# S5 state projection of the earlier tokens: one pass over a chunk at a time, or over four chunks at once

## Chip, cores and metric

The kernel runs on the 8 cores of one Trainium2 chip, as one launch. The metric is the device time in microseconds of the slowest core.

## The reference, cut to what matters

The layer mixes a diagonal complex state-space part (S5) and a gating part, then an MLP, over 8192 tokens of width 2048. Only the S5 part matters here:

```python
def s5_mixer(u, a_re, a_im, b_re, b_im, c_re, c_im, d, log_dt, glu_w, glu_b):
    ...
    dt = jnp.exp(log_dt.astype(jnp.float32))[:, None]
    a_bar = jnp.exp(lam * dt)                        # 64 groups x 64 states, complex
    b_bar = ((a_bar - 1.0) / lam)[..., None] * b_mat
    bu = jnp.einsum('bsgh,gph->bsgp', uf.astype(jnp.complex64), b_bar)
    a_seq = jnp.broadcast_to(a_bar, bu.shape)
    _, states = lax.associative_scan(_scan_combine, (a_seq, bu), axis=1)
    y = jnp.einsum('bsgp,ghp->bsgh', states, c_mat).real + d.astype(jnp.float32) * uf
```

with `u` the first 1024 columns of `rmsnorm(x) @ w_in`. The scan runs over all tokens, so the state at the first token of a core depends on every token before it.

## The kernel before, in words

Each core owns 1024 tokens and computes the layer for them. The state that enters its tokens it computes itself, without talking to the others: it walks over 8 shards of 1024 tokens (`for sh in range(8)`), seven earlier ones (zeros where there are none) and its own. This walk is the stage that the change touches. All engines run one instruction list each, in program order, written out by `P.op`; a wait is put in front of an instruction wherever one of its buffers (`Buf`) was last written or read by another engine, and also where its own engine wrote what it reads.

A shard goes like this:

- ScalarE squares the 16 slices of the shard's activations (`sqb`, 128x1024 each). TensorE sums them with 128 small matmuls (8 chunks x 16 slices, one column each), ScalarE takes the root, VectorE the reciprocal: `rc`, one factor for each token.
- For each of 8 chunks of 128 tokens: 32 matmuls of 512 columns project the chunk onto the 1024 S5 channels, into the two halves (two banks) of `PA[:, 0:1024]`. ScalarE writes them out, scaled by `rc`, as bf16 into `zt` (two buffers). The same two banks of `PA` take the next chunk, so the next chunk's matmuls wait for this write. In program order `vprime` of the chunk before stands behind them.
- `vprime(sh, c)`: 64 matmuls with 32 columns each, one for each of 32 pairs of groups and real or imaginary part, weigh the chunk's tokens with the powers of a (`Em3`) into all four banks of `PB`. Then, for each half of the pairs: ScalarE copies 1024 columns of `PB` to `Vb` (bf16, two buffers), and VectorE for real and imaginary part multiplies `Vb` by the input matrix (`BbmR`, `BbmI`, 128x1024) into `tVs`, and sums it to 16 columns of `ylall`.
- After the 8 chunks VectorE combines `ylall` into the running state `H0` (complex products with the powers in `AW`), or for the own shard into the chunk states `hl`.

GpSimd starts the loads of the next shard (`load_prev`, 16 DMAs of 256 KB of bf16) into the other of two buffers once the shard that lay there is done. After the walk there is a barrier, and then the rest of the layer, which the change doesn't touch.

The calls that set the order of the work around the change are these (in the loop over shards):

```python
            for c in range(8):
                ...  # 32 projection matmuls into PA[:, 0:1024], then the write to zt
                if c > 0:
                    vprime(sh, c - 1)
            vprime(sh, 7)
```

Of the kernel before, what the change touches and what calls it, by code (L numbers as in the profile page):

```python
# [7 lines left out]
F32 = mybir.dt.float32  # L8
# [130 lines left out]
def build(mode, stage=None):  # L139
# [31 lines left out]
    with stack:  # L171
        P = Prog(nc, stack)

        def tap(name, ap, shape, dt, bufs):
            if stage != name:
                return False
            dd = nc.dram_tensor("dbg", list(shape), dt, kind="ExternalOutput").ap()
            P.barrier()
            tok = P.op("sp", lambda e: e.dma_start(out=dd, in_=ap), reads=list(bufs), dma=True)
            P._wait("sp", tok)  # L180
            with nc.Block() as block:
                P.emit(block)
            return True
# [4 lines left out]
        def A(off_kb, nelem, dt=BF16):  # L188
            esz = 2 if dt == BF16 else 4
            a = arena[:, int(off_kb * 512): int(off_kb * 512) + nelem * esz // 2]  # L190
            return a if dt == BF16 else a.bitcast(dt)

        def sb(name, shape, dt):
            return stack.enter_context(nc.sbuf_tensor("t_" + name, list(shape), dt))
# [275 lines left out]
        for k in range(16):  # L470
            P.op("dve", lambda e, k=k: e.tensor_scalar(out=Wssm[:, k, :], in0=Wssm[:, k, :], scalar1=g_mix[:, k:k + 1], scalar2=None, op0=ALU.mult),
                 reads=[b_Wssm, b_cols], writes=[b_Wssm])
        AW = A(86, 512, F32).rearrange("p (c r a) -> p c r a", c=8, r=2); b_AW = Buf("AW")
        P.op("dve", lambda e: e.tensor_copy(out=AW[:, 7, :, :], in_=a127[:, :, :]), reads=[b_a], writes=[b_AW])
        for c in range(6, -1, -1):
            cmul("dve", AW[:, c, 0, :], AW[:, c, 1, :], a128r, a128i, AW[:, c + 1, 0, :], AW[:, c + 1, 1, :], sm[:, 0, 0, :], sm[:, 0, 1, :],
# [1 line left out]
        xb = [A(128 + 32 * i, 16 * 1024).rearrange("p (k t) -> p k t", k=16) for i in range(2)]  # L478
        b_xb = [[Buf("xb%d_%d" % (i, k)) for k in range(16)] for i in range(2)]
        sqb = A(96, 16 * 1024).rearrange("p (k t) -> p k t", k=16); b_sqb = [Buf("sqb%d" % k) for k in range(16)]  # L480
        zt = [A(80 + 2 * i, 1024) for i in range(2)]; b_zt = [Buf("zt0"), Buf("zt1")]
        tVs = [A(84, 1024), A(72, 1024)]; b_tVs = [Buf("tV0"), Buf("tV1")]
        Vb = [A(92, 1024), A(94, 1024)]; b_Vb = [Buf("Vb0"), Buf("Vb1")]
        cmt = A(88, 4 * 256, F32).rearrange("p (j c a) -> p j c a", j=4, c=8); b_cmt = Buf("cmt")
        ylall = sb("ylall", [128, 8, 2, 32], F32); b_ylall = Buf("ylall")
        rc = sb("rc", [128, 8], F32); b_rc = Buf("rc")
# [7 lines left out]
                P.op("pool", lambda e, k=k: e.dma_start(out=xb[i][:, k, :], in_=xTp_d[sh][k * 128:(k + 1) * 128, :]),  # L494
                     writes=[b_xb[i][k]], dma=True)

        def vprime(sh, c):
            zi = c % 2
            for j in range(64):
                pr = j // 2  # L500
                P.op("pe", lambda e, j=j, pr=pr, zi=zi: e.matmul(PB[:, 32 * j:32 * j + 32], lhsT=Em3[:, j, :], rhs=zt[zi][:, 32 * pr:32 * pr + 32],
                                                               start=True, stop=True), reads=[b_Em, b_zt[zi]], writes=[bPB[j // 16]])
            for hq in range(2):
                rb = [bPB[2 * hq], bPB[2 * hq + 1]]
                asl = slice(16 * hq, 16 * hq + 16)
                vb, bvb = Vb[hq], b_Vb[hq]
                P.op("act", lambda e: e.activation(out=vb, in_=PB[:, 1024 * hq:1024 * hq + 1024], func=AF.Copy), reads=rb, writes=[bvb])
                vb4 = vb.rearrange("p (a r c) -> p a r c", a=16, r=2)
                for ri, Bm in enumerate((BbmR, BbmI)):
                    tv, btv = tVs[ri], b_tVs[ri]  # L510
                    tv4 = tv.rearrange("p (a r c) -> p a r c", a=16, r=2)
                    P.op("dve", lambda e: e.tensor_tensor(out=tv4, in0=vb4, in1=Bm[:, asl, :, :], op=ALU.mult),
                         reads=[bvb, b_Bbm], writes=[btv])
                    P.op("dve", lambda e: e.tensor_reduce(out=ylall[:, c, ri, asl], in_=tv4, axis=AX.XY, op=ALU.add),
                         reads=[btv], writes=[b_ylall])

        xh = A(128, 16 * 512, F32).rearrange("p (k t) -> p k t", k=16)
        load_prev(0)
        for sh in range(8):
            own = (sh == 7)  # L520
            xs, b_xs = xb[sh % 2], b_xb[sh % 2]
            if own:
                for k in range(16):
                    P.op("sp", lambda e, k=k: e.dma_start(out=xh[:, k, :], in_=xT_d[k * 128:(k + 1) * 128, 0:512]),
                         writes=[b_x0[k], b_xb[0][k]], dma=True)
            for k in range(16):
                P.op("act", lambda e, k=k: e.activation(out=sqb[:, k, :], in_=xs[:, k, :], func=AF.Square), reads=[b_xs[k]], writes=[b_sqb[k]])
            if sh + 1 < 8:
                load_prev(sh + 1)
            for c in range(8):  # L530
                for k in range(16):
                    P.op("pe", lambda e, k=k, c=c: e.matmul(PA[:, 1024 + c:1024 + c + 1], lhsT=sqb[:, k, 128 * c:128 * c + 128], rhs=ones_col,
                                                          start=(k == 0), stop=(k == 15)), reads=[b_sqb[k], b_ones], writes=[bPA[2]])
            P.op("act", lambda e: e.activation(out=rc[:], in_=PA[:, 1024:1032], func=AF.Sqrt, scale=1.0 / D, bias=eps_c[:]),
                 reads=[bPA[2], b_eps], writes=[b_rc])
            P.op("dve", lambda e: e.reciprocal(out=rc[:], in_=rc[:]), reads=[b_rc], writes=[b_rc])
            for c in range(8):
                zi = c % 2
                for h in range(2):
                    for k in range(16):  # L540
                        P.op("pe", lambda e, k=k, h=h, c=c: e.matmul(
                            PA[:, 512 * h:512 * h + 512], lhsT=xs[:, k, 128 * c:128 * c + 128], rhs=Wssm[:, k, 512 * h:512 * h + 512],
                            start=(k == 0), stop=(k == 15)), reads=[b_xs[k], b_Wssm], writes=[bPA[h]])
                P.op("act", lambda e, zi=zi, c=c: e.activation(out=zt[zi], in_=PA[:, 0:1024], func=AF.Identity, scale=rc[:, c:c + 1]),
                     reads=[bPA[0], bPA[1], b_rc], writes=[b_zt[zi]])
                if own and c == 0 and tap("zt0", zt[0], [128, 1024], BF16, [b_zt[0]]):
                    return nc
                if own and c == 0 and tap("rc", rc[:], [128, 8], F32, [b_rc]):
                    return nc
                if c > 0:  # L550
                    vprime(sh, c - 1)
            vprime(sh, 7)
            if own:
                P.barrier()
                P.op("dve", lambda e: e.memset(hl[:, 0, :, :], 0.0), writes=[b_hl])
                for c in range(8):
                    cmul("dve", sm[:, 2, 0, :], sm[:, 2, 1, :], a127r, a127i, ylall[:, c, 0, :], ylall[:, c, 1, :], sm[:, 0, 0, :], sm[:, 0, 1, :],
                         [b_a, b_ylall], [b_sm])
                    cmul("dve", sm[:, 3, 0, :], sm[:, 3, 1, :], a128r, a128i, hl[:, c, 0, :], hl[:, c, 1, :], sm[:, 1, 0, :], sm[:, 1, 1, :],
                         [b_a, b_hl], [b_sm])  # L560
                    P.op("dve", lambda e, c=c: e.tensor_tensor(out=hl[:, c + 1, :, :], in0=sm[:, 2, :, :], in1=sm[:, 3, :, :], op=ALU.add),
                         reads=[b_sm], writes=[b_hl])
            else:
                cmul("dve", cmt[:, 0, :, :], cmt[:, 1, :, :], AW[:, :, 0, :], AW[:, :, 1, :], ylall[:, :, 0, :], ylall[:, :, 1, :],
                     cmt[:, 2, :, :], cmt[:, 3, :, :], [b_AW, b_ylall], [b_cmt])
                P.op("dve", lambda e: e.tensor_reduce(out=sm[:, 4, 0, :], in_=cmt[:, 0, :, :].rearrange("p c a -> p a c"), axis=AX.X, op=ALU.add),
                     reads=[b_cmt], writes=[b_sm])
                P.op("dve", lambda e: e.tensor_reduce(out=sm[:, 4, 1, :], in_=cmt[:, 1, :, :].rearrange("p c a -> p a c"), axis=AX.X, op=ALU.add),
                     reads=[b_cmt], writes=[b_sm])
                cmul("dve", sm[:, 2, 0, :], sm[:, 2, 1, :], a1024r, a1024i, H0[:, 0, :], H0[:, 1, :], sm[:, 0, 0, :], sm[:, 0, 1, :],  # L570
                     [b_apw, b_H0], [b_sm])
                P.op("dve", lambda e: e.tensor_tensor(out=H0[:], in0=sm[:, 2, :, :], in1=sm[:, 4, :, :], op=ALU.add),
                     reads=[b_sm], writes=[b_H0])
        P.barrier()
        for hf in range(2):
# [421 lines left out]
```

How the kernel before makes its waits and increments, by code:

```python
    def _wait(self, eng, tok):  # L69
        k = (eng, tok.key)
        if self.waited.get(k, 0) >= tok.val:
            return
        self.waited[k] = tok.val
        sem, val = tok.sem, tok.val
        self.ops[eng].append(lambda e: e.wait_ge(sem, val))
# [8 lines left out]
    def op(self, eng, fn, reads=(), writes=(), dma=False):  # L84
# [14 lines left out]
            self._wait(eng, t)  # L99
        if dma:
            tgt = writes[0] if writes else reads[0]
            if tgt.dsem is None:
                self.nd += 1
                tgt.dsem = ("d%d" % self.nd, self.stack.enter_context(self.nc.semaphore("ds%d" % self.nd)))
            key, sem = tgt.dsem
            self.dsems[key] = sem
            self.dcnt[key] = self.dcnt.get(key, 0) + 16
            tok = Tok(key, sem, self.dcnt[key], "dma")
            self.ops[eng].append(lambda e: fn(e).then_inc(sem, 16))
        else:
            self.ecnt[eng] += 1
            sem = self.esem[eng]
            tok = Tok(eng, sem, self.ecnt[eng], eng)
            self.ops[eng].append(lambda e: fn(e).then_inc(sem, 1))
        for b in reads:
            b.r[tok.key] = tok
        for b in writes:
```

## Time and profile before

| what | value |
|---|---|
| time, median of 2 runs | 3123.21 us (3112.37 to 3134.05) |
| the profiled execution | 3144.24 us, span of its slowest core (core 5) 3142.7 us |
| spans of the other cores in it | 3089.2 to 3135.4 us |
| TensorE busy | 2163.5 us (69% of the span), 15936 matmuls |
| VectorE busy | 1222.7 us (39%) |
| ScalarE busy | 724.6 us (23%) |
| the walk over the shards on core 5 | from 250.18 us (first projection matmul) to 1016.66 us (last sum on VectorE) |

Times in the profile are microseconds from the start of the span of core 5. "Busy" is the time in which an engine has an instruction in work; a matmul's end is modelled, and matmuls overlap. An arrow in brackets names what ended the idle time in front of a row. A row "x32" is a run of 32 instructions of one kind, with the time from the first's start to the last's end.

### The profile page before, as it was taken

The page shows a single profiled execution, that of the slowest core. Times are in us where ns is not written, and L with a number is a line of the kernel's source. Part 1 is how long each engine was busy: PE and PEld are TensorE (multiplying, and loading weights), DVE is VectorE, ACT ScalarE, POOL GpSimd, SP SyncE. Part 2 cuts the span into 40 slices and gives each one's busy share as a digit, 9 for nine tenths or more (in the row PEclk, how much of TensorE's full clock was granted, in tenths as well). Part 3 has the DMA queues.
Part 4 walks back from the last instruction along what each step waited for, and adds up shares of the span by engine and source line. Part 5 has one row for each costly group of instructions (what it writes and reads, how often), then busy time and mean ns, then how long its engine had stood idle before and what let it go on. Part 6 is the DMA issues. An engine that isn't in the chain of part 4 may idle for free.

```text
span 3142.7 us, 40681 instructions; the slowest of 8 cores (3089.2 to 3142.7 us)
## 1 busy us (share of the span) xinstructions
PE 2163.5 (69%) x15936; PEld 1113.7 (35%) x15936; DVE 1222.7 (39%) x2003; ACT 724.6 (23%) x1217; POOL 303.3 (10%) x305
## 2 busy tenths in 40 slices
PE   0108777897777209945556427849989999989993
PEld 0104444454444004734444203314334443334440
DVE  4515667765667350068885541131100011110003
ACT  2113444434443201124444120111110001110002
POOL 0030111100100011100000401001111111111000
PEclk9658888998888559978887658869999999999885
DMA  2084333203310127700002128437778777786652
GB/s 85 17 93 68 55 55 55 42 17 53 55 55 1 54 38 73 75 1 1 1 1 25 17 55 120 40 34 70 70 69 80 72 69 68 68 74 67 67 54 107
DMA packets 400812, 166.58 MB, mean 53 GB/s; under 512 B 374512, under 2 KB 374512, under 8 KB 400240
## 3 DMA queue, kind: packets, MB, share of 16 engines
q0 software_dynamic: 389824, 128.47, 39.0%
q1 hardware_dynamic: 10800, 35.51, 3.3%
q8 instruction: 130, 2.13, 0.3%
q14 instruction: 58, 0.48, 0.1%
HBM read 284.02 MB, written 8.39 MB: 93 GB/s over the span
## 4 chain that ended last, share of the span: by engine, by line
PE 59%; DMA 13%; DVE 13%; ACT 9%; issue 5%; POOL 1%; DVEq 0%; ACTq 0%; SPq 0%; POOLq 0%
PE PA L88 37%; PE PB L88 22%; DVE arena L88 10%; ACT arena L88 9%; DMA arena<-w_up 7%; DMA arena<-w_in 2%; DMA arena<-w_out 1%; DMA arena<-w_down 1%; DMA arena<-xTp 1%; DVE t_sm L88 1%; DVE t_ylall L88 1%; DMA arena<-pE 1%; POOL arena L88 1%; DVE t_ypre L88 1%; DVEq L75 0%
## 5 line engine op out<-in xcount | busy, mean ns | idle before, releaser
L88 PE MATMUL PA<-arena 128*128 128x512 bf16 (+1 forms) x5792 | 1184.4, 366 | 250.2 <-DMA arena<-w_in 79.6
L88 PEld LDWEIGHTS PA<-arena 128*128 128x128 bf16 x5792 | 547.4, 103 | 837.6 <-issue 366.5
L88 PE MATMUL PB<-arena 128*128 128x32 bf16 (+2 forms) x7840 | 815.0, 258 | 40.0 <-DMA arena<-w_up 21.8
L88 DVE TENSOR_TENSOR arena<-arena 128x512 bf16<-128x512 bf16 (+4 forms) x656 | 374.5, 579 | 797.4 <-ACT arena L88 791.7
L88 PEld LDWEIGHTS PB<-arena 128*128 128x128 bf16 x7840 | 444.9, 98 | 391.3 <-issue 119.0
L88 ACT ACTIVATE arena<-arena 128x1024 bf16<-128x1024 bf16 (+4 forms) x219 | 210.1, 1007 | 688.3 <-DVE arena L88 474.8
L88 DVE TENSOR_REDUCE t_ylall<-arena 128x16 f32<-128x1024 bf16 x256 | 312.3, 1220 | 27.1 <-DVE arena L88 0.9
L88 ACT ACTIVATE arena<-PB 128x1024 bf16<-128x1024 f32 (+1 forms) x216 | 183.4, 850 | 330.5 <-PE PB L88 282.5
L88 PE MATMUL PA<-t_ones_bf,arena 128*128 128x1 bf16 x1024 | 44.8, 165 | 264.9 <-ACT arena L88 150.3
L88 DVE TENSOR_TENSOR arena<-PA,arena 128x512 bf16<-128x512 f32 (+1 forms) x152 | 101.4, 684 | 308.6 <-PE PA L88 307.2
L88 DVE TENSOR_TENSOR arena<-PB,arena 128x512 bf16<-128x512 f32 (+1 forms) x152 | 101.4, 684 | 271.2 <-PE PB L88 264.6
L88 ACT ACTIVATE arena<-PA 128x512 bf16<-128x512 f32 (+1 forms) x92 | 60.1, 653 | 614.3 <-PE PA L88 608.3
L88 PE MATMUL PA<-arena,t_ones_bf 128*128 128x512 bf16 (+1 forms) x160 | 75.0, 529 | 140.0 <-ACT arena L88 140.0
L88 ACT ACTIVATE arena<-PA,t_rc 128x1024 bf16<-128x1024 f32 x64 | 71.3, 1115 | 374.3 <-PE PB L88 310.6
L88 PEld LDWEIGHTS PA<-t_ones_bf,arena 128*128 128x128 bf16 x1024 | 37.3, 104 | 272.9 <-issue 272.9
L88 POOL DMA_DIRECT2D arena<-w_up x64 | 73.1, 1142 | 514.8 <-PE PA L88 176.5
L88 POOL DMA_DIRECT2D arena<-xTp x128 | 68.4, 547 | 534.8 <-PE PA L88 526.5
L88 PE MATMUL PA<-t_tri_bf,arena 128*128 128x128 bf16 x512 | 39.4, 238 | 79.6 <-DVE t_ypre L88 51.5
L88 DVE RECIPROCAL arena<-arena 128x512 f32<-128x512 f32 (+1 forms) x8 | 39.6, 4953 | 140.0 <-ACT arena L88 139.8
L88 POOL DMA_DIRECT2D arena<-w_down x32 | 53.7, 1678 | 403.4 <-PE PA L88 229.6
L88 PE MATMUL PB<-t_tri_bf,arena 128*128 128x128 bf16 x512 | 36.4, 227 | 79.0 <-DVE t_ypre L88 79.0
L88 PEld LDWEIGHTS PA<-arena,t_ones_bf 128*128 128x128 bf16 (+1 forms) x160 | 13.1, 103 | 197.6 <-issue 193.6
(75 smaller groups left out, 757.5 us busy)
## 6 DMA issues: line engine op xcount, KB each, us to landing
arena<-xTp POOLq DMA_DIRECT2D x128, 256.0 KB, 14.6
arena<-w_up POOLq DMA_DIRECT2D x64, 512.0 KB, 7.5
arena<-w_down POOLq DMA_DIRECT2D x32, 1024.0 KB, 11.9
arena<-w_in POOLq DMA_DIRECT2D x32, 512.0 KB, 6.9
arena<-xT SPq DMA_DIRECT2D x32, 256.0 KB, 5.2
arena<-xT SPq DMA_DIRECT2D x16, 512.0 KB, 17.8
arena<-w_out POOLq DMA_DIRECT2D x16, 512.0 KB, 8.3
yT<-arena SPq DMA_DIRECT2D x16, 512.0 KB, 3.5
```

What stands on the lines that cost most here:

```text
L88: fn = lambda e: getattr(e, name_)(*a_, **k_)
```

## The change

The chunks of a shard are taken in two halves of four. The four chunks of a half are projected one after the other, with nothing between them, into one tile `ztq` of four parts. Then `vprime_half` does the state projection for all four: the pairs go in 8 groups of 4 pairs, a group being 8 matmuls with 128 columns (32 of each of the four chunks), one `ScalarE` copy of 1024 columns, and for real and imaginary part a multiply (the input matrix read again for each chunk, with a step of 0), a sum over 32 columns into a small tile `rtmp` (32 sums), and a new small add of two parts of it into `ylall`. A group writes one of two halves of `PB` (two banks), and `Vb`, `tVs` and the halves of `PB` have two buffers, as before. Some tiles have other places in SBUF.

```diff
-        def vprime(sh, c):
-            zi = c % 2
-            for j in range(64):
-                pr = j // 2
-                P.op("pe", lambda e, j=j, pr=pr, zi=zi: e.matmul(PB[:, 32 * j:32 * j + 32], lhsT=Em3[:, j, :], rhs=zt[zi][:, 32 * pr:32 * pr + 32],
-                                                               start=True, stop=True), reads=[b_Em, b_zt[zi]], writes=[bPB[j // 16]])
-            for hq in range(2):
...
+        ztq = A(72, 4096).rearrange("p (c f) -> p c f", c=4); b_ztq = [Buf("ztq%d" % i) for i in range(4)]
+        PBq = [PB[:, 1024 * i:1024 * i + 1024].rearrange("p (a r c f) -> p a r c f", a=4, r=2, c=4) for i in range(2)]
+        rtmp = sb("rtmp", [128, 2, 8, 4], F32); b_rtmp = [Buf("rtmp0"), Buf("rtmp1")]
+
+        def vprime_half(sh, half):
+            for tg8 in range(8):
+                st = tg8 % 2
+                bks = [bPB[2 * st], bPB[2 * st + 1]]
+                for pl in range(4):
+                    pr = 4 * tg8 + pl
+                    for ri in range(2):
+                        j = 2 * pr + ri
+                        P.op("pe", lambda e: e.matmul(PBq[st][:, pl, ri, :, :], lhsT=Em3[:, j, :], rhs=ztq[:, :, 32 * pr:32 * pr + 32],
+                                                      start=True, stop=True), reads=[b_Em] + b_ztq, writes=[bks[pl // 2]])
+                vb, bvb = Vb[st], b_Vb[st]
+                P.op("act", lambda e: e.activation(out=vb, in_=PB[:, 1024 * st:1024 * st + 1024], func=AF.Copy), reads=bks, writes=[bvb])
+                vb4 = vb.rearrange("p (q c f) -> p q c f", q=8, c=4)
+                for ri, Bm in enumerate((BbmR, BbmI)):
+                    tv, btv = tVs[ri], b_tVs[ri]
+                    tv4 = tv.rearrange("p (q c f) -> p q c f", q=8, c=4)
+                    bm = Bm[:, 4 * tg8:4 * tg8 + 4, :, :].rearrange("p a r f -> p (a r) f").unsqueeze(2).broadcast_to([128, 8, 4, 32])
+                    P.op("dve", lambda e: e.tensor_tensor(out=tv4, in0=vb4, in1=bm, op=ALU.mult), reads=[bvb, b_Bbm], writes=[btv])
+                    P.op("dve", lambda e: e.tensor_reduce(out=rtmp[:, ri, :, :], in_=tv4, axis=AX.X, op=ALU.add),
+                         reads=[btv], writes=[b_rtmp[ri]])
+                    r5 = rtmp[:, ri, :, :].rearrange("p (a r) c -> p a r c", r=2)
+                    P.op("dve", lambda e: e.tensor_tensor(out=ylall[:, 4 * half:4 * half + 4, ri, 4 * tg8:4 * tg8 + 4].rearrange("p c a -> p a c"),
+                                                          in0=r5[:, :, 0, :], in1=r5[:, :, 1, :], op=ALU.add),
+                         reads=[b_rtmp[ri]], writes=[b_ylall])
...
-            for c in range(8):
-                zi = c % 2
...
-                if c > 0:
-                    vprime(sh, c - 1)
-            vprime(sh, 7)
+            for half in range(2):
+                for cc in range(4):
+                    c = 4 * half + cc
+                    for h in range(2):
+                        for k in range(16):
+                            P.op("pe", lambda e, k=k, h=h, c=c: e.matmul(
+                                PA[:, 512 * h:512 * h + 512], lhsT=xs[:, k, 128 * c:128 * c + 128], rhs=Wssm[:, k, 512 * h:512 * h + 512],
+                                start=(k == 0), stop=(k == 15)), reads=[b_xs[k], b_Wssm], writes=[bPA[h]])
+                    P.op("act", lambda e, cc=cc, c=c: e.activation(out=ztq[:, cc, :], in_=PA[:, 0:1024], func=AF.Identity, scale=rc[:, c:c + 1]),
+                         reads=[bPA[0], bPA[1], b_rc], writes=[b_ztq[cc]])
+                vprime_half(sh, half)
```

## Rows read from the trace of the kernel before

**Rows 1.** Busy time by stage on core 5: start:end, length, engines (instructions), TensorE clock, DMA
```profile
250.18:929.00 678.82, 533.69 (x6273) 302.19 (x6273) 445.28 (x560) 285.85 (x288) 50.74 (x96) 0.86 0.29 49
929.00:1016.66 87.66, 71.50 (x774) 38.69 (x770) 59.03 (x65) 25.44 (x25) 0.00 (x0) 0.89 0.01 1
```

**Rows 2.** Timeline in the middle of a shard: start, length, engine, what, [idle before]
```profile
366.39 7.07 PE L88 MATMUL PA<-arena 128*128 128x512 bf16 x32
...
373.29 1.75 PE L88 MATMUL PB<-arena 128*128 128x32 bf16 x64
373.55 1.11 ACT L88 ACTIVATE arena<-PA,t_rc 128x1024 bf16<-128x1024 f32 x1 [5.30 <-PE PB L88]
...
374.70 2.12 ACT L88 ACTIVATE arena<-PB 128x1024 bf16<-128x1024 f32 x2
...
374.89 7.07 PE L88 MATMUL PA<-arena 128*128 128x512 bf16 x32
375.83 0.69 DVE L88 TENSOR_TENSOR arena<-arena 128x1024 bf16<-128x1024 bf16 x1 [0.78 <-ACT arena L88]
376.62 1.22 DVE L88 TENSOR_REDUCE t_ylall<-arena 128x16 f32<-128x1024 bf16 x1
377.76 0.68 DVE L88 TENSOR_TENSOR arena<-arena 128x1024 bf16<-128x1024 bf16 x1
```

**Rows 3.** Timeline at the head of the first shard and of the last
```profile
250.18 9.69 PE L88 MATMUL PA<-arena 128*128 128x512 bf16 x32
...
260.08 1.11 ACT L88 ACTIVATE arena<-PA,t_rc 128x1024 bf16<-128x1024 f32 x1 [7.47 <-PE PA L88]
...
261.33 7.07 PE L88 MATMUL PA<-arena 128*128 128x512 bf16 x32 [1.47 <-ACT arena L88]
...
929.00 9.90 PE L88 MATMUL PA<-arena 128*128 128x512 bf16 x32
...
940.37 4.91 PE L88 MATMUL PA<-arena 128*128 128x512 bf16 x22 [1.47 <-ACT arena L88]
```

**Rows 4.** Timeline at the end of the second shard and the start of the third
```profile
421.07 1.02 ACT L88 ACTIVATE arena<-PB 128x1024 bf16<-128x1024 f32 x1 [1.72 <-DVE arena L88]
...
424.91 1.02 ACT L88 ACTIVATE arena<-PB 128x1024 bf16<-128x1024 f32 x1 [2.82 <-DVE arena L88]
...
425.83 15.24 ACT L88 ACTIVATE arena<-arena 128x1024 bf16<-128x1024 bf16 x16
...
444.22 9.95 PE L88 MATMUL PA<-arena 128*128 128x512 bf16 x32
```

**Rows 5.** Stage table again: middle of a shard, pause between shards, first matmuls after it
```profile
364.50:415.90 51.40, 51.40 (x582) 28.53 (x580) 42.58 (x47) 18.95 (x18) 2.27 (x5) 1.00 0.03 3
425.80:444.20 18.40, 5.43 (x128) 4.59 (x129) 12.17 (x24) 15.27 (x17) 0.00 (x0) 0.50 0.84 144
444.20:448.50 4.30, 4.30 (x18) 1.61 (x15) 0.20 (x1) 0.27 (x1) 0.00 (x0) 0.50 0.00 0
```

**Rows 6.** Timeline of TensorE, later stages: matmuls with 128 columns
```profile
1303.36 14.46 PE L88 MATMUL PB<-arena 128*128 128x128 bf16 x256
...
1376.31 1.86 PE L88 MATMUL PA<-t_tri_bf,arena 128*128 128x128 bf16 x16 [28.05 <-DVE arena L88]
...
1391.35 1.05 PE L88 MATMUL PB<-t_tri_bf,arena 128*128 128x128 bf16 x16 [1.75 <-DVE t_ypre L88]
```

**Rows 7.** Groups by shape, whole span: count, busy us, mean ns, idle before
```profile
L88 DVE TENSOR_REDUCE t_ylall<-arena 128x16 f32<-128x1024 bf16 x256 | 312.3, 1220 | 27.1 <-DVE arena L88 0.9
L88 DVE TENSOR_TENSOR arena<-arena 128x1024 bf16<-128x1024 bf16 x256 | 175.0, 684 | 181.6 <-ACT arena L88 181.6
...
L88 DVE TENSOR_REDUCE t_sm<-arena 128x32 f32<-128x256 f32 x14 | 7.7, 590 | 0.7
...
L88 DVE TENSOR_TENSOR arena<-arena 128x256 f32<-128x256 f32 x14 | 6.0, 425 | 1.5
```

**Rows 8.** Timeline of VectorE, small operations between shards
```profile
341.17 0.69 DVE L88 TENSOR_TENSOR t_sm<-t_apw,t_H 128x32 f32<-128x32 f32 x4
341.96 0.49 DVE L88 TENSOR_TENSOR t_sm<-t_sm 128x32 f32<-128x32 f32 x2
```

More of the change, by code:

```diff
@@ L472, in build @@
                  reads=[b_Wssm, b_cols], writes=[b_Wssm])
-        AW = A(86, 512, F32).rearrange("p (c r a) -> p c r a", c=8, r=2); b_AW = Buf("AW")
+        AW = A(92, 512, F32).rearrange("p (c r a) -> p c r a", c=8, r=2); b_AW = Buf("AW")
         P.op("dve", lambda e: e.tensor_copy(out=AW[:, 7, :, :], in_=a127[:, :, :]), reads=[b_a], writes=[b_AW])
@@ L480, in build @@
         sqb = A(96, 16 * 1024).rearrange("p (k t) -> p k t", k=16); b_sqb = [Buf("sqb%d" % k) for k in range(16)]
-        zt = [A(80 + 2 * i, 1024) for i in range(2)]; b_zt = [Buf("zt0"), Buf("zt1")]
-        tVs = [A(84, 1024), A(72, 1024)]; b_tVs = [Buf("tV0"), Buf("tV1")]
-        Vb = [A(92, 1024), A(94, 1024)]; b_Vb = [Buf("Vb0"), Buf("Vb1")]
+        tVs = [A(84, 1024), A(86, 1024)]; b_tVs = [Buf("tV0"), Buf("tV1")]
+        Vb = [A(80, 1024), A(82, 1024)]; b_Vb = [Buf("Vb0"), Buf("Vb1")]
         cmt = A(88, 4 * 256, F32).rearrange("p (j c a) -> p j c a", j=4, c=8); b_cmt = Buf("cmt")
@@ L495, in load_prev @@
                      writes=[b_xb[i][k]], dma=True)
-        def vprime(sh, c):
-            zi = c % 2
-            for j in range(64):
-                pr = j // 2
-                P.op("pe", lambda e, j=j, pr=pr, zi=zi: e.matmul(PB[:, 32 * j:32 * j + 32], lhsT=Em3[:, j, :], rhs=zt[zi][:, 32 * pr:32 * pr + 32],
-                                                               start=True, stop=True), reads=[b_Em, b_zt[zi]], writes=[bPB[j // 16]])
-            for hq in range(2):
[L504 to L508, printed above, removed]
+        xh = A(128, 16 * 512, F32).rearrange("p (k t) -> p k t", k=16)
@@ L509, in vprime @@
                 for ri, Bm in enumerate((BbmR, BbmI)):
                     tv, btv = tVs[ri], b_tVs[ri]
[L511 to L515, printed above, removed]
@@ L536, in build @@
             P.op("dve", lambda e: e.reciprocal(out=rc[:], in_=rc[:]), reads=[b_rc], writes=[b_rc])
-            for c in range(8):
-                zi = c % 2
[L539 to L549, printed above, removed]
-                if c > 0:
-                    vprime(sh, c - 1)
-            vprime(sh, 7)
+            for half in range(2):
[9 more added lines that the diff above has]
+                vprime_half(sh, half)
+            if own and tap("ylall", ylall[:], [128, 8, 2, 32], F32, [b_ylall]):
+                return nc
+            if own and tap("yl0", ylall[:, 0, :, :], [128, 2, 32], F32, [b_ylall]):
+                return nc
+            if own and tap("yl5", ylall[:, 5, :, :], [128, 2, 32], F32, [b_ylall]):
+                return nc
             if own:
@@ L591, in build @@
         if tap("hn", hn, [128, 16, 1024], BF16, b_hn):
+            return nc
+        if tap("hl1", hl[:, 1, :, :], [128, 2, 32], F32, [b_hl]):
             return nc
```

1 line of the change is left out of this document (removed).

## The prediction, made before the changed kernel was run

> **What bounds the kernel now.** I read the table of stages first: the walk over eight shards takes 678.82 us for seven of them (96.97 us each) and 87.66 us for the last, a quarter of the span, and the change touches nothing else [rows 1]. Then the timeline inside a shard. In its middle TensorE has no gap at all: 51.40 of 51.40 us busy at clock 1.00, that is 2.4 GHz [rows 2, 5]. The beat is 8.50 us (366.39 to 374.89): 6.90 us for a chunk's 32 projection matmuls and 1.60 us for the 64 small ones of `vprime`. The reader is to see what those 1.60 us are good for: while they run, ScalarE empties `PA` (1.11 us), so the next chunk starts without a wait. Where no `vprime` stands between two chunks, behind the first chunk of a shard, TensorE waits 1.47 us for exactly that [rows 3]. VectorE needs four times 1.93 us (375.83 to 377.76) = 7.7 us in a beat and stays just inside it, beside TensorE. Last, the end of a shard: with no projection left to run beside it, VectorE sets the pace. ScalarE's copies wait for it (`Vb` has two buffers), the 16 squares stand behind those copies in ScalarE's queue, and TensorE starts the next shard 18.39 us after the first square (425.83 to 444.22) [rows 4].
>
> **Projection of four chunks in a row.** Each chunk now pays 7.07 us plus the wait of 1.47 us, 8.54 us, against 8.50 us for projection and `vprime` together before. So taking `vprime` out of the gaps gives back nothing: its 1.60 us were spent in a wait that now shows. A shard's first chunk comes out of an idle TensorE; the eight of them last 8.33 to 9.95 us in place of 7.07, and from its start to the second chunk's start I read 9.79 to 11.42 us, mean 10.70; the first and the last of the eight are shown [rows 3]. From the start of a shard to the first matmul of `vprime_half`: 10.70 + 3 x 8.54 = 36.3 us.
>
> **VectorE's work for a group.** Multiply to sum 0.79 us (375.83 to 376.62) [rows 2]; sum to the new add, which reads it, 1.22 + 0.10 us (the gap to a dependent operation, 341.86 to 341.96); the add itself 0.17 us (four independent ones of 32 columns in 0.69 us, the last 0.19) [rows 7, 8]. That makes 2.29 us for one part and 4.58 us for a group of two, 36.6 us for a half, where four chunks took 30.8 us before. Two prices are not in the trace. (a) The multiply reads the matrix again with a step of 0. Below, it stays at 684 ns; above, it runs at the sum's rate for the same 1024 elements, 1220 ns [rows 7]. I take 684 ns, as operands, type and count are those of that row. Of the Trainium skill, the Vector Engine (DVE) Microarchitecture Reference, section 5.1, says the same for this pattern: two 16-bit sources with one row read again and again kept the double rate on trn2. (b) The sum writes 32 results, not 16. The 590 ns for 32 results of 256 elements are 165 ns more than the 425 ns of a multiply of that size [rows 7]; the bound is thus 0 to 0.17 us for each sum. I take 0 and put the other end in the range. Nothing makes either cheaper than the row.
>
> **TensorE's and ScalarE's work.** 8 matmuls of 128 columns take 8 x 56 ns = 0.45 us at full clock and 0.85 us at half (14.46 us for 256; 1.86 us for 16) [rows 6]. That is 3.6 us a half against 6.4 us before: a saving of 2.8 us, 45 us in all 16 halves, if TensorE were what is waited for. A ScalarE copy stays at 1.02 us [rows 4].
>
> **Where the wait goes.** Count from T, the first matmul of `vprime_half`. The first copy starts at 0.75 (0.45 plus a matmul's own way of some 0.2 and the hand-over), and VectorE 1.13 us behind it (374.70 to 375.83) at 1.9. Group g is on VectorE from 1.9 + 4.58 g. TensorE may write group g+2 of `PB` when copy g is done, and copy g may write `Vb` when VectorE has done its second multiply of group g-2, 2.29 + 0.68 + 0.10 = 3.07 us into that group. So TensorE runs four groups ahead of VectorE and no more. The last group's matmuls wait for copy 5, which starts at 1.9 + 3 x 4.58 + 3.07 = 18.7, ends at 19.7, and lets them go at 19.9. Copy 7 starts at 1.9 + 5 x 4.58 + 3.07 = 27.9 and ends at 28.9. The next half's projections stand behind those matmuls in TensorE's list, so they wait as well.
> - First half to second: the matmuls of the last group at half clock, 0.85 us, so chunk 4 starts at 20.7. TensorE has been nearly idle for 20 us, as it is in the pause between shards, where the granted clock is 0.50 and stays so for the first 4 us of matmuls [rows 5]; so chunk 4 costs the 10.70 us of a first chunk. (It ends behind copy 7, so ScalarE is free for it.) Three chunks more: the second T lies at 20.7 + 10.70 + 3 x 8.54 = 57.0. VectorE was done at 38.5 and idles.
> - Second half to the next shard: the squares follow copy 7 on ScalarE, 28.9, then 18.4 us as before: 47.3.
> - Sum: 36.3 + 57.0 + 47.3 = 140.6 us a shard against 96.97: +43.6, for seven +305.4.
> - Last shard, up to VectorE's end: 36.3 + 57.0 + 1.9 + 36.6 = 131.8 against 87.66: +44.1.
> The loads are no part of it: in a shard they took the pause with DMA at 0.84 and none in its middle [rows 5], and they get more time. VectorE's reciprocal for `rc` stands behind its eight groups (38.5) and a few small operations, and is needed only after 47.3. The other moved tiles cost nothing.
>
> **The number.** +350 us on the profiled execution's 3144.2 us is 3494 us. That execution is 21 us above the median of the runs shown, so for the median 3473 us, 11% slower. A measurement of this kernel can tell about 2%, some 62 us, from no change.
>
> The clock is worth a sentence of its own. The Trainium skill, TensorE: Matmul & The Clock Gate, section on oscillation, holds that pauses between bursts of matmuls bring the clock down again and again; the trace agrees at the shards' heads [rows 5]. By that rule every chunk 4 starts cold; if it started warm, chunk 5 would be bound by copy 7 instead (28.9, its write of 1.11, and 0.14 to the next matmul as at a shard's head now: 30.1 for 31.4) and the total be 10 us less.
>
> **Rivals.**
> - *The broadcast multiply loses its rate.* 0.54 us more for each, 1.07 for a group. Copy 7 comes 6.4 us later (twelve multiplies), and chunk 4's write waits for it: +5.1 us in each first half, +6.4 in each second, +92 us, 3565 us. For it: nothing in this trace has a step of 0. Against it: the innermost run is still 32 elements of 16 bits. 0.08.
> - *TensorE is not held by VectorE, but by ScalarE's copies alone*, if `Vb` came free early. Copies follow each other at 1.06 us (2.12 for two [rows 2]), chunk 4 starts at 7.7, T to T is 41.8, and the pause 27.7: a shard of 105.8, the last one 116.6. +91 us, 3214 us. Against it: the two waits of ScalarE for VectorE, 1.72 and 2.82 us, at the end of each shard now [rows 4]. 0.03.
> - *Not slower: TensorE's own work decides.* With fewer and wider matmuls nothing else is waited for, and the 45 us come off: 3078 us. It decides from the point where a group takes VectorE no longer than TensorE, 0.45 us; even within 2%, `vprime_half` may hold TensorE for no more than some 4 us, and six copies alone take 6.4. VectorE's 4.58 us for a group is ten times too long. That the change doesn't do what it says would be this in reverse: the count of these matmuls would not fall from 4096 (8 shards x 8 chunks x 64) to 1024. Together 0.03.
>
> **Chances and range.** The forecast has 0.83, the rest is unnamed. Its own range: the new add hidden (0.34 us less a group: 1.2 and 1.9 us in the two halves, -25) and a warm chunk 4 (-10), with some 15 us between runs, gives 3425; the dearer sums (+0.34 us a group, +24 us) give some 3515. The range goes on to the first rival with the same scatter, 3575. Slower by over 2%: 0.96; within 2%: 0.03; faster: 0.01.
>
> **What the profile would show.** Right: between the last projection of a half and the next 128x512 matmul TensorE idles some 15 us, ended by ScalarE, and ScalarE's copies wait for VectorE; a group on VectorE repeats every 4.6 us; four chunks start 8.5 us apart; a shard takes 140 us. Wrong: a multiply near 1220 ns, a sum above 1220 ns, an add above 0.2 us, chunk 4 in 7.07 us, or a pause before the squares that isn't ended by copy 7. The number fails most easily by VectorE's step for a group: each 0.1 us of it moves the total by some 8 us.

## The result: 10.5% slower, and the profile after

The changed kernel takes 3445.7 us (median of 11 runs) against 3112.28 us (10 runs): ratio 1.1054, 95% interval 1.1027 to 1.1082. In some executions the cores of one die run at a lower clock and take longer; the medians are of all executions, the ratios and their intervals only of those without this, so the loss is taken from the ratio here: 328 us (0.1054 x 3112). The forecast was 3473 us, its range 3425 to 3575. The profiled execution took 3444.28 us with a span of 3442.5 us. The walk over the shards, 250.86 to 1336.49, is 1085.6 us long against 766.5 [rows 1]: 319 of the 328 us. The rest of the span is 2356.9 us, and was 2376.2; the change doesn't touch it, and the two traces don't agree on it closely enough to place the last 9 us. TensorE's matmuls in the walk are 3974, and were 7047 [rows 1], 3073 fewer: the 4096 small ones have become 1024, as the edit says.

The table of stages of the changed kernel (columns as in [rows 1]): seven shards, the last shard, the stretch from the first matmul of `vprime_half` to chunk 4, and the first part of chunk 4:
```profile
250.86:1208.50 957.64, 547.11 (x3585) 283.78 (x3585) 484.43 (x784) 284.41 (x288) 50.74 (x96) 0.76 0.20 35
1208.50:1336.49 127.99, 71.97 (x389) 35.62 (x386) 64.69 (x97) 25.33 (x25) 0.00 (x0) 0.78 0.00 1
424.18:444.20 20.02, 6.67 (x64) 5.34 (x65) 16.54 (x25) 6.03 (x6) 0.00 (x0) 0.55 0.00 0
444.26:447.50 3.24, 3.24 (x12) 1.23 (x11) 2.93 (x5) 0.79 (x1) 0.00 (x0) 0.61 0.00 0
```
A shard is 136.8 us long (957.64 / 7), where it was 96.97. In the third row TensorE works for 6.67 of 20.02 us and VectorE for 16.54: VectorE sets the pace there, in a place where TensorE had no gap before [rows 2, 5].

The timeline of the changed kernel in its second shard, to be read beside [rows 2, 3]:
```profile
388.67 8.77 PE L88 MATMUL PA<-arena 128*128 128x512 bf16 x32
...
398.91 7.07 PE L88 MATMUL PA<-arena 128*128 128x512 bf16 x32 [1.47 <-ACT arena L88]
...
407.33 7.07 PE L88 MATMUL PA<-arena 128*128 128x512 bf16 x32 [1.36 <-ACT arena L88]
...
424.18 1.05 PE L88 MATMUL PB<-arena 128*128 128x128 bf16 x16 [1.36 <-ACT arena L88]
...
426.01 0.69 DVE L88 TENSOR_TENSOR arena<-arena 128x1024 bf16<-128x1024 bf16 x1 [35.69 <-ACT arena L88]
...
433.43 1.02 ACT L88 ACTIVATE arena<-PB 128x1024 bf16<-128x1024 f32 x1 [3.41 <-DVE arena L88]
...
434.60 1.01 PE L88 MATMUL PB<-arena 128*128 128x128 bf16 x8 [3.42 <-ACT arena L88]
...
437.86 1.02 ACT L88 ACTIVATE arena<-PB 128x1024 bf16<-128x1024 f32 x1 [3.41 <-DVE arena L88]
```
Read it downwards as the prediction's chain: three more chunks, each behind a wait for ScalarE's write of the one before; then groups, in which a copy waits for VectorE (3.41 us) and TensorE for that copy (3.42 us); copies follow every 4.43 us. VectorE idled 35.69 us before the first group: it has nothing to do while four chunks are projected, and holds everybody afterwards.

TensorE at the end of the half and later in the shard (chunks 4 and 5, the second half's first group, the next shard's first chunk):
```profile
443.45 1.01 PE L88 MATMUL PB<-arena 128*128 128x128 bf16 x8 [3.42 <-ACT arena L88]
444.26 8.31 PE L88 MATMUL PA<-arena 128*128 128x512 bf16 x32
...
453.93 7.07 PE L88 MATMUL PA<-arena 128*128 128x512 bf16 x32 [1.36 <-ACT arena L88]
...
479.20 1.05 PE L88 MATMUL PB<-arena 128*128 128x128 bf16 x16 [1.36 <-ACT arena L88]
...
525.54 8.61 PE L88 MATMUL PA<-arena 128*128 128x512 bf16 x32
```
One group of VectorE in the changed kernel, in the half before:
```profile
344.22 0.69 DVE L88 TENSOR_TENSOR arena<-arena 128x1024 bf16<-128x1024 bf16 x1 [19.88 <-ACT arena L88]
345.01 1.22 DVE L88 TENSOR_REDUCE t_rtmp<-arena 128x32 f32<-128x1024 bf16 x1
346.34 0.18 DVE L88 TENSOR_TENSOR t_ylall<-t_rtmp 128x16 f32<-128x16 f32 x1
346.43 0.68 DVE L88 TENSOR_TENSOR arena<-arena 128x1024 bf16<-128x1024 bf16 x1
...
348.65 0.69 DVE L88 TENSOR_TENSOR arena<-arena 128x1024 bf16<-128x1024 bf16 x1
```
The group repeats after 4.43 us (344.22 to 348.65). The groups by shape, whole span, that answer to [rows 7]:
```profile
L88 DVE TENSOR_REDUCE t_rtmp<-arena 128x32 f32<-128x1024 bf16 x256 | 312.3, 1220 | 27.5 <-DVE arena L88 1.4
L88 DVE TENSOR_TENSOR arena<-arena 128x1024 bf16<-128x1024 bf16 x256 | 176.2, 688 | 439.2 <-ACT arena L88 438.5 <-issue 0.7
...
L88 DVE TENSOR_TENSOR t_ylall<-t_rtmp 128x16 f32<-128x16 f32 x256 | 47.9, 187 | 27.3 <-DVE t_rtmp L88 0.9
```
The broadcast multiply takes 688 ns (684 before), the sum into 32 results 1220 ns as into 16. VectorE's idle time ahead of the multiply is 439.2 us in place of 181.6 [rows 7]: in sum it waits more than before, although within each half's groups it is what the others wait for. The waits in one shard, 388.67 to 525.54 (engine and tile, released by, us in all, times, longest):
```profile
ACT arena L88 <- DVE arena L88: 35.0, 11, 3.4
...
PE PB L88 <- ACT arena L88: 29.3, 12, 3.4
```

### The profile page after: what moved, and what is told of

Its sections match the earlier page's. It is cut to its first block, busy times and chain, and to the rows that moved or that the text cites. A ratio compares the mean times of both kernels' runs of the same rounds, so it can differ in the third digit from the quotient of the medians.

```text
span 3442.5 us, 35033 instructions; the slowest of 8 cores (3404.7 to 3442.5 us)
## 1 busy us (share of the span) xinstructions
PE 2144.2 (62%) x12864; PEld 1086.8 (32%) x12864; DVE 1267.7 (37%) x2259; ACT 722.5 (21%) x1217; POOL 303.2 (9%) x305
## 3 DMA queue, kind: packets, MB, share of 16 engines
q1 hardware_dynamic: 10800, 35.51, 3.0%
## 4 chain that ended last, share of the span: by engine, by line
PE 51%; DVE 19%; DMA 12%; ACT 11%; issue 5%; POOL 1%; DVEq 1%; ACTq 0%; SPq 0%; POOLq 0%
PE PA L88 34%; PE PB L88 17%; DVE arena L88 12%; ACT arena L88 10%; DMA arena<-w_up 7%; DVE t_rtmp L88 5%; DMA arena<-w_in 2%; DMA arena<-w_out 1%; DVE t_sm L88 1%; DMA arena<-xTp 1%; DMA arena<-pE 1%; POOL arena L88 1%; DVE t_ylall L88 1%; DVE t_ypre L88 1%; DVEq L75 0%
## 5 line engine op out<-in xcount | busy, mean ns | idle before, releaser
L88 PE MATMUL PA<-arena 128*128 128x512 bf16 (+1 forms) x5792 | 1171.2, 363 | 318.3 <-DMA arena<-w_in 79.9
L88 PE MATMUL PB<-arena 128*128 128x512 bf16 (+1 forms) x4768 | 792.7, 327 | 271.5 <-ACT arena L88 240.3
L88 PEld LDWEIGHTS PB<-arena 128*128 128x128 bf16 x4768 | 415.4, 105 | 620.7 <-issue 314.7
L88 DVE TENSOR_REDUCE t_rtmp<-arena 128x32 f32<-128x1024 bf16 x256 | 312.3, 1220 | 27.5 <-DVE arena L88 1.4
L88 PE MATMUL PA<-arena,t_ones_bf 128*128 128x512 bf16 (+1 forms) x160 | 75.2, 531 | 143.8 <-ACT arena L88 143.8
L88 ACT ACTIVATE arena<-PA,arena 128x128 bf16<-128x128 f32 x256 | 69.4, 381 | 47.5 <-PE PA L88 47.5
## 6 DMA issues: line engine op xcount, KB each, us to landing
arena<-w_down POOLq DMA_DIRECT2D x32, 1024.0 KB, 10.5
```

The source lines that it names most:

```text
L88: fn = lambda e: getattr(e, name_)(*a_, **k_)
```

## Experiments

The runs fall in three sets, each on a chip of its own and each with its own time of the kernel before (about 3113, 3117 and 3126 us); a ratio is to that time, and kernels of different sets are compared by their ratios.

**Order alone.** From the kernel before: four chunks' projections, then their four old `vprime`; `zt` with four buffers.
```diff
-                if c > 0:
-                    vprime(sh, c - 1)
-            vprime(sh, 7)
+                if c % 4 == 3:
+                    for cv in range(c - 3, c + 1):
+                        vprime(sh, cv)
```


> The kernel before with its order alone changed: four chunks projected into four buffers, then the old state projection (32 columns a matmul, one chunk at a time) for the four. Theory A (the order and the two buffers between ScalarE and VectorE cost the time, not the form of the instructions): eight pieces of VectorE's work follow each other at 3.85 us in place of the 4.43 us measured after the change; TensorE is let go 1.6 us earlier in each first half and the squares 2.8 us earlier in each second, 35 us less than the changed kernel: about 3410 us, ratio to before 1.095. Rival B (the grouped form costs the time: the additional adds, the sum with 32 results, the matmuls with rows of four chunks): near the time before, 3112 to 3170 us.

Measured: 3387.09 us, 1.0873 (1.0846 to 1.0899). So the order by itself costs 272 of the 328 us (0.0873 x 3112), with the small matmuls and VectorE's operations as before. In its timeline (second shard):
```profile
414.38 1.75 PE L88 MATMUL PB<-arena 128*128 128x32 bf16 x64
...
423.40 1.02 ACT L88 ACTIVATE arena<-PB 128x1024 bf16<-128x1024 f32 x1 [2.82 <-DVE arena L88]
```
The copy waits for VectorE as in the changed kernel, 2.82 us instead of 3.41. The kernel is 23 us faster than I expected: these matmuls need only the first chunk's `zt`, and start without a wait as the fourth projection ends; in the changed kernel a group needs all four and waits 1.36 us for the fourth write (16 halves: 22 us).

**Without the new add.** The sum runs over both parts at once and writes `ylall` itself; the result is the same.
```diff
-                    P.op("dve", lambda e: e.tensor_reduce(out=rtmp[:, ri, :, :], in_=tv4, axis=AX.X, op=ALU.add), ...
-                    ... tensor_tensor(out=ylall[...], in0=r5[:, :, 0, :], in1=r5[:, :, 1, :], op=ALU.add) ...
+                    tv5 = tv.rearrange("p (a r c f) -> p a c r f", a=4, r=2, c=4)
+                    ... tensor_reduce(out=ylall[...].rearrange("p c a -> p a c"), in_=tv5, axis=AX.XY, op=ALU.add) ...
```


> The changed kernel, but each sum goes over the real and the imaginary part at once and straight into its 16 results, so the additional add is gone. Theory A: a group on VectorE takes 2 x 1.93 = 3.85 us in place of 4.43 us; first halves 1.9 us shorter, second halves 3.0 us: 39 us less than the changed kernel, about 3407 us. It also sizes the step of the forecast by which each 0.1 us of a group moves the total by some 8 us (0.58 us: 46 us by that step). Rival B: most of the 333 us comes back, below 3200 us. If the sum's read in four dimensions costs more than 1220 ns, less than 39 us.

Measured: 3412.25 us, 1.0964 (1.0948 to 1.0981). The sum over two axes costs no more (1221 ns) and a group takes 3.85 us, 0.58 less:
```profile
L88 DVE TENSOR_REDUCE t_ylall<-arena 128x16 f32<-128x1024 bf16 x256 | 312.7, 1221 | 27.2 <-DVE arena L88 0.9
```
The total falls by 28 us by the ratios (33 by the medians), not by 39. Its timeline says where the rest went:
```profile
419.18 1.05 PE L88 MATMUL PB<-arena 128*128 128x128 bf16 x16 [1.36 <-ACT arena L88]
...
437.21 9.43 PE L88 MATMUL PA<-arena 128*128 128x512 bf16 x32
```
Chunk 4 starts 18.03 us after the first group in place of 20.02 to 20.08, but its matmuls take 9.43 us (9.2 to 9.5 in the eight shards; 8.19 on average in the changed kernel). That is 1.2 us more in each of the eight first halves, some 10 us in all: part of what VectorE gives back, TensorE's clock takes again.

**Five buffers between ScalarE and VectorE.** Everything else of the change stays.
```diff
-        Vb = [A(80, 1024), A(82, 1024)]
+        vbx = sb("vbx", [128, 2 * 1024], BF16)
+        Vb = [A(80, 1024), A(82, 1024), A(94, 1024)] + [vbx[:, 1024 * i:1024 * i + 1024] for i in range(2)]
...
-                vb, bvb = Vb[st], b_Vb[st]
+                vb, bvb = Vb[tg8 % 5], b_Vb[tg8 % 5]
```


> The changed kernel with five buffers between ScalarE's copies and VectorE in place of two. Theory A: the copies no longer wait for VectorE, chunk 4 starts 7.5 us after the first matmul of the state projection in place of 20.1 us, and half to half is 41.3 us in place of 55.0. In the second half the squares start 15 us behind that matmul instead of 28, but the reciprocal for rc now stands behind VectorE's eight groups and the state update (42.6 us), so the first chunk of the next shard waits some 6 us for it. A shard takes 111 us in place of 136.6, and the kernel about 3235 us, ratio 1.04. Rival C (the exposed waits for PA between chunks are the cost): about 3446 us, unchanged.

Measured: 3245.96 us, 1.0429 (1.0411 to 1.0446): 195 us less than the changed kernel by the ratios, from three buffers, with no operation cheaper or fewer. Its timeline:
```profile
399.62 1.05 PE L88 MATMUL PB<-arena 128*128 128x128 bf16 x16 [1.36 <-ACT arena L88]
...
407.82 7.20 PE L88 MATMUL PA<-arena 128*128 128x512 bf16 x32
```
8.20 us from the first group to chunk 4 instead of 20.08, and chunk 4 at nearly full clock. That is the chain of the prediction shown: it is the buffers that tie TensorE to VectorE. Two things are late next, the last copies of a shard and the shard's head:
```profile
455.38 1.02 ACT L88 ACTIVATE arena<-PB 128x1024 bf16<-128x1024 f32 x1 [3.41 <-DVE arena L88]
456.30 15.23 ACT L88 ACTIVATE arena<-arena 128x1024 bf16<-128x1024 bf16 x16
```
```profile
371.11 0.20 DVE L88 RECIPROCAL t_rc<-t_rc 128x8 f32<-128x8 f32 x1
371.40 1.11 ACT L88 ACTIVATE arena<-PA,t_rc 128x1024 bf16<-128x1024 f32 x1 [9.06 <-DVE t_rc L88]
```
Of eight copies two still wait for VectorE, so the squares start 14.65 us behind the second half's first matmul (441.65), and the next shard 33.0 us behind it (46.3 in the changed kernel). At the head the reciprocal stands behind VectorE's groups, and the first write behind it: the second chunk starts 11.66 us after the first here, 10.24 in the changed kernel.

**Projections in alternate banks.** Chunk c writes `PA` banks 0 and 1 or 2 and 3.
```diff
-                                PA[:, 512 * h:512 * h + 512], ...
+                                PA[:, 1024 * (c % 2) + 512 * h:1024 * (c % 2) + 512 * h + 512], ...
```


> The changed kernel with the projections going alternately into two banks and the other two of PA, so that a chunk doesn't wait until the one before it is written out. Theory A: three waits of 1.4 to 1.5 us a half go, 4.4 us in each of 16 halves, 70 us: 3376 us, and the pauses in the state projection stay as they are. Rival C: this is the main cost, and the kernel falls to below 3200 us.

Measured: 3379.84 us, 1.0857 (1.0838 to 1.0875), 61 us less by the ratios. The waits between chunks are gone (one entry of 128 matmuls), those behind VectorE remain:
```profile
380.13 30.36 PE L88 MATMUL PA<-arena 128*128 128x512 bf16 x128
...
426.69 1.01 PE L88 MATMUL PB<-arena 128*128 128x128 bf16 x8 [3.41 <-ACT arena L88]
```
So the waits for `PA` are worth a fifth of the loss (61 of 328 us), and the three more buffers of `Vb` more than half of it (195).

**The change's groups, spread.** The grouped matmuls, multiplies, sums and adds stay as they are; two groups of the last half stand behind each chunk of the next one, across shards too (`ztq` twice). The squares stay at the head of a shard.
```diff
-                vprime_half(sh, half)
+            if H > 0:
+                groups(H - 1, [2 * cc, 2 * cc + 1])
```


> The change's groups, unchanged in form, but two of them behind each chunk of the next half (also across shards), so that projections run beside VectorE again; squares still in one piece between shards. Theory A (order): the pauses of TensorE inside a shard go. VectorE's 16 groups and the state update take 76 us a shard, and the squares wait for the last copy: about 96.7 us a shard, as before the change, plus some 20 us for the eight groups left at the very end: about 3130 us, within 2% of before. Rival B (the grouped form costs the time): at or near the changed kernel, above 3350 us.

Measured: 1.0124 (1.0077 to 1.0170), lowest 3150.18 us. The squares of the second and of the eighth shard:
```profile
320.26 15.23 ACT L88 ACTIVATE arena<-arena 128x1024 bf16<-128x1024 bf16 x16
...
903.53 15.23 ACT L88 ACTIVATE arena<-arena 128x1024 bf16<-128x1024 bf16 x16
```
Between them lie six shards of 97.2 us each, as before. Nearly nine tenths of the loss are gone with no operation removed: it lay in the order. The kernel is still 39 us slower than the one before, where I expected some 20. Its walk is 796.4 us long, 30 more than before, and the part of it that I see longer is the last eight groups, which have no chunk beside them; the other 9 us I can't place.

**The old form, its order improved.** From the kernel before: `vprime` one chunk behind, across shards too; the next shard's 16 squares in fours behind chunks 3 to 6; its 128 one-column sums and `rc` behind chunk 7.
```diff
+            if g > 0:
+                vprime(sh, (c + 7) % 8)
+            if sh < 7 and 3 <= c <= 6:
+                squares(sh + 1, range(4 * (c - 3), 4 * (c - 3) + 4))
+            if sh < 7 and c == 7:
+                sumsq(sh + 1); make_rc(sh + 1)
```


> The old form (32 columns a matmul, one chunk at a time, always one chunk behind the projection, also across shards) with the next shard's squares four at a time behind chunks 3 to 6, and its sums behind chunk 7. If the pause between shards is ScalarE's squares and VectorE's tail, it goes: 8 x 8.50 + 3.0 = 71 us a shard in place of 97, 186 us less than before: 2926 us. Rival: TensorE, busy without a pause, is granted a lower clock, or the squares collide with ScalarE's writes: less than half of it, above 3020 us.

Measured: 2980.6 us, the lowest of four executions, without a ratio here; the kernel is run again below. Its timeline at a shard's end and the table of stages for the same place:
```profile
391.64 7.07 PE L88 MATMUL PA<-arena 128*128 128x512 bf16 x32
...
400.15 4.24 PE L88 MATMUL PA<-t_ones_bf,arena 128*128 128x1 bf16 x128
...
404.37 9.68 PE L88 MATMUL PA<-arena 128*128 128x512 bf16 x32
```
```profile
391.60:398.50 6.90, 6.90 (x40) 3.17 (x37) 6.49 (x8) 5.67 (x6) 2.16 (x5) 1.00 0.22 7
400.20:404.30 4.10, 4.10 (x132) 4.07 (x128) 3.46 (x5) 1.80 (x2) 3.51 (x8) 0.83 1.05 162
404.37:408.40 4.03, 4.03 (x11) 1.54 (x11) 3.82 (x5) 0.27 (x1) 1.19 (x3) 0.50 1.06 159
```
TensorE has no gap, and yet its clock falls from 1.00 to 0.83 during the 4.24 us of one-column matmuls and to 0.50 behind them (1.2 GHz), and the next chunk takes 9.68 us. This is much of why a shard takes 75.2 us (329.15 to 404.37) and not the 71 expected, which counted 3.0 us for the one-column matmuls and nothing for the clock. Transfers run at the same place (DMA 1.05), which is why this needed another look, below.

**The change's groups in that order.** The same edits on the spread groups.

> As the spread groups, with the early squares as well. Now VectorE is what is left: 16 halves of 35.4 us, seven updates of 5.4 us and 36 us at the head: 643 us for the walk in place of 766, 2989 us. Slower than the old form under the same order by some 60 us, since its groups cost VectorE 0.58 us each more and TensorE's saving is hidden. Rival B' (TensorE's saving of the grouped form counts once the order is mended): at or below the old form, 2880 to 2926 us.

Measured: 0.9741 (0.9700 to 0.9781), lowest 3029.68 us. Faster than the kernel before, and slower than the old form in the same order.

**The same, the sum straight into `ylall`, `PA` in pairs.**

> Groups spread, early squares, the sum straight into its 16 results, and the projections alternating between two pairs of banks of PA. TensorE needs 6.9 + 0.9 us a chunk, VectorE 7.7: the walk takes 16 x 30.8 + 7 x 5.4 + 34 = 565 us, and the kernel 2911 us, a little below the old form under the same order (2926), which stays at 8.5 us a chunk on TensorE. Rival: the granted clock falls with TensorE nearly always busy, or the sum costs more than 1.22 us: above 2940 us.

Measured: 0.9556 (0.9495 to 0.9618), lowest 2968.59 us. My number (2911) was missed, as in the two kernels before it. Two things that it left out stand at a shard's end:
```profile
382.18 3.62 PE L88 MATMUL PA<-t_ones_bf,arena 128*128 128x1 bf16 x128 [3.54 <-ACT arena L88]
```
TensorE waits 3.54 us for ScalarE before the one-column matmuls, and the next chunk's matmuls take 9.32 us instead of 7.07.

**The old form in the improved order again**, for a ratio; the kernel is the same.

> The old form with early squares once more, as only one of its executions could be compared: 2981 us, ratio 0.956 to 0.958, and 50 us faster than the change's own groups under the same order (3031 us).

Measured: 0.9614 (0.9577 to 0.9651), lowest 2992.15 us. That is 120 us less than before, not the 186 first expected, and 40 us less than the change's own groups in the same order (0.9741).

**The sums in two bursts.** Squares in 5, 5 and 6 behind chunks 3 to 5, and:
```diff
-                sumsq(sh + 1); make_rc(sh + 1)
+            if sh < 7 and c == 6:
+                sumsq(sh + 1, range(4))
+            if sh < 7 and c == 7:
+                sumsq(sh + 1, range(4, 8)); make_rc(sh + 1)
```


> As the old form with early squares, but the 128 one-column matmuls of a shard in two bursts of 64, behind chunks 6 and 7. In the run with one burst of 4.2 us the granted clock fell to 0.50 right after it though TensorE had no pause, and the first chunk of the next shard took 9.5 us from start to start in place of 6.9. Theory D (the one-column matmuls count as idleness for the clock): with bursts of 2.1 us the clock stays, 2.6 us less for each of seven shards, and 1.2 us less where they themselves ran slow: some 20 to 27 us less, 2957 us. Rival (the clock falls for another reason, such as the transfers that run at that moment): unchanged, 2981 us.

Measured: 0.9560 (0.9543 to 0.9578), 0.0054 or some 17 us less than one burst; the intervals just touch, so the gain is likely and not shown. The table of stages: first burst, what follows it, second burst, what follows that.
```profile
389.04:391.20 2.16, 2.11 (x71) 1.94 (x68) 1.33 (x3) 1.92 (x3) 0.00 (x0) 1.00 0.03 8
391.25:395.00 3.75, 3.75 (x10) 1.40 (x10) 3.54 (x5) 0.00 (x0) 0.00 (x0) 0.54 0.00 0
401.23:403.30 2.07, 2.06 (x71) 2.02 (x67) 1.04 (x2) 1.72 (x2) 1.73 (x5) 1.00 1.07 161
403.48:410.30 6.82, 6.78 (x31) 2.94 (x31) 6.26 (x8) 0.27 (x1) 2.91 (x6) 1.00 1.04 156
```
The clock fell to 0.54 where no transfer ran (DMA 0.03 and 0.00), and stayed at 1.00 where transfers ran at 1.07. So the transfers are not the cause. A burst of one-column matmuls stands right in front of every slow chunk of this walk but its first, and with the shorter burst the slow chunk moved with it, from behind chunk 7 to behind chunk 6. But the second burst, of the same length, is followed by no fall. So a burst alone isn't shown to be the cause; what tells the two apart stays open.

**The groups in the improved order, the sum straight into `ylall`, `PA` not in pairs.**

> Grouped form, sum straight into 16 results, early squares, PA as before the change (no alternation). VectorE has the same work as with the old form, TensorE 0.9 us in place of 1.6 us behind each chunk. Theory A: the saving is hidden by ScalarE's write of PA (the next chunk waits 0.46 us after the groups), so a chunk takes 8.42 us for 8.50, 5 us in all, and the eight groups left at the end cost 24 us more: 2995 to 3005 us. Rival B' (TensorE's saving shows in full, 0.7 us a chunk): 45 us less than the old form plus the tail, 2960 us.

Measured: 0.9676 (0.9648 to 0.9703), lowest 2993.45 us. Its timeline:
```profile
334.33 7.07 PE L88 MATMUL PA<-arena 128*128 128x512 bf16 x31 [0.57 <-ACT arena L88]
341.23 1.06 PE L88 MATMUL PB<-arena 128*128 128x128 bf16 x16
342.75 7.07 PE L88 MATMUL PA<-arena 128*128 128x512 bf16 x31 [0.46 <-ACT arena L88]
```
Two groups take TensorE 1.06 us; ScalarE isn't done with `PA` by then, and TensorE waits 0.46 us more. A chunk takes 8.42 us, where the old form took 8.50 [rows 2]: the saving is hidden, as theory A has it.

**The same with `PA` in pairs** (the fastest of the groups, again).

> The fastest kernel so far once more beside the others: 2969 us, ratio 0.953 to 0.956; 25 to 35 us faster than the same without alternating banks of PA, since a chunk takes 7.8 us on TensorE in place of 8.42 and VectorE's 7.7 us and the update come next.

Measured: 0.9559 (0.9541 to 0.9576), lowest 2984.45 us.
```profile
326.72 7.07 PE L88 MATMUL PA<-arena 128*128 128x512 bf16 x31
333.63 1.06 PE L88 MATMUL PB<-arena 128*128 128x128 bf16 x16
334.52 7.07 PE L88 MATMUL PA<-arena 128*128 128x512 bf16 x31
```
Now the wait is gone and a chunk takes 7.80 us. This is the only place where the change's saving of TensorE's time can be seen in full, and it needs the second pair of banks. The kernel beats both kernels of the change, as the old form with two bursts does (0.9560); between these two no difference was measured.

## Why the prediction was right, and where its sizes were off

The mechanism was right: TensorE is tied to VectorE by two buffers on each side of ScalarE's copies, and the waits lie where the prediction has them. The loss was forecast at 350 us and measured at 328. The time was 27 us too high in all, of which 11 us are not the mechanism's: the two runs shown before the change had a median of 3123.21 us, ten runs have 3112.28.

- *A chunk in a row pays its write.* Forecast 8.54 us, measured 8.42 (398.91 to 407.33). The wait is 1.47 us only behind a shard's first chunk, which is where I had read it; behind the others it is 1.36.
- *Head of a shard to the first group.* Forecast 36.3 us, measured 35.51 (388.67 to 424.18). The first chunk's step is 10.24 us in this shard, where I had taken the mean of 10.70.
- *VectorE's group.* Forecast 4.58 us, measured 4.43. The two unknown prices came out at the value taken: the multiply takes 688 ns, and 32 results cost no more than 16. The Trainium skill, Vector Engine (DVE) Microarchitecture Reference, section 5.1, reports the double rate for two 16-bit sources of which one is a row read again and again; the trace agrees (688 ns against 684 without). The term that was mis-sized is the add: it holds VectorE for some 0.10 us (346.34 to 346.43), not 0.17. I had divided the time of four additions that are twice as wide, and the next multiply starts before the add's recorded end.
- *TensorE four groups ahead and no more.* Chunk 4 was forecast 20.7 us behind the first group and came at 20.08 (424.18 to 444.26); the squares were forecast 28.9 us behind the second half's first group and came at 27.9. Five buffers brought the first of these to 8.20, as this chain has it.
- *Chunk 4 starts cold.* The granted clock is 0.55 in the pause and 0.61 in the first 3 us after it. But the step was 9.67 us in this shard (444.26 to 453.93), not 10.70: chunk 4's matmuls took 8.19 us on average over eight shards, those of a shard's first chunk 8.65 in the same trace and 9.23 in the trace before. So the price of a first chunk, read before, was too dear for both. "Idles some 15 us" was 13.4 (20.02 less 6.67).
- *Sums.* First half's groups to the second's: 57.0 us forecast, 55.0 measured (424.18 to 479.20). From there to the next shard: 47.3 and 46.3 (to 525.54). A shard: 140.6 and 136.9. The last shard: 131.8 and 128.0. The walk: +350 and +319. All misses have the same sign. Three sizes were read too dear: the wait (1.47 for 1.36), the add (0.17 for 0.10) and the cold chunk (by 1.0 us). Nothing in the working made them err to the same side; that they all did, and stayed small, is chance.
- *"Each 0.1 us of a group moves the total by some 8 us"* failed. Taking 0.58 us away gave some 28 us, 5 for each 0.1. The wait became shorter as it should (18.03 us for 20.08), but the chunk behind it took 9.2 to 9.5 us instead of 8.19. Why the clock came back later there, no run shows: with the order alone changed, where VectorE's pieces also follow at 3.85 us, that chunk took 8.0 to 8.4 us in seven of eight shards and 9.60 in one.
- *The rivals.* The multiply at the sum's rate is refuted by 688 ns. The state in which ScalarE's copies alone hold TensorE had 3214 us as its price; with five buffers it came true in the first half of a shard only, and the kernel took 3246. The price had left out that two of the second half's copies still wait for VectorE, so that the next shard starts 33.0 us behind the half's first matmul and not 27.7, and, with less weight, that the reciprocal stands behind VectorE's groups. TensorE's own work decides nowhere here, and only in part once the order is mended and `PA` has pairs (8.50 to 7.80 us a chunk).
- *By parts.* The order costs 272 us, the grouped form on top of it 56 (1.1054 less 1.0873): the wait for the fourth `zt` and the adds. In the two other orders the same form, adds included, costs some 40 us (1.0124 against 1; 0.9741 against 0.9614), and with the sum straight into `ylall` some 20 (0.9676 against 0.9614).

The pauses between the chunks are worth a look of their own. 1.36 us without a matmul in every 8.42 us left the chunks at 7.07 us and the clock at 1.00. The Trainium skill, TensorE: Matmul & The Clock Gate, section on PSUM-queue depth-cycling, tells of a kernel where short idle times between groups of matmuls made the clock swing; here they did not, and the measurement decides.

## What to carry to other kernels

Before small operations are gathered into fewer, ask what they were covering: here 1.60 us of small matmuls hid the emptying of `PA`, and VectorE's 31 us of work a half ran beside the projections. Count how far the first engine can run ahead of the last (PSUM buffers plus SBUF buffers, here four groups of 4.43 us); where a batch is longer than that, as the eight groups here are, its rest runs at the slowest engine's pace. Keep the gathered form but spread it behind the large matmuls, with spare banks for these, and the saving can show (7.80 us a chunk for 8.50); here that kernel came out as fast as the old form with its order improved, and no faster.

## What the runs showed of the hardware

- TensorE's granted clock fell behind a burst of matmuls with one column, though TensorE had no gap: 128 of them in 4.24 us, clock 0.83 and then 0.50, and the next chunk took 9.68 us for 7.07. Of two bursts of 64 a shard, the first was followed by a slow chunk (8.4 to 8.5 us in six of seven shards), the second never.
- The first chunk behind a sparse stretch of some 20 us was not equally slow each time: 8.19 us on average where a group came each 4.43 us, 9.2 to 9.5 where one came each 3.85 us, and 8.0 to 9.6 with the small matmuls of the old form. What sets it stays open.
- A sum of 1024 elements took 1220 ns whether it wrote 16 results or 32, and 1221 ns over two axes with a strided operand.
- A multiply of 1024 16-bit elements took 688 ns with one operand read again at a step of 0, and 684 ns without.
